# Pooled projections of latent layer 1 among the chunks of its gated linear attention, passed through memory

### What does this kernel compute?

```python
def multiscale_pool(u):             # u = zz['pool_x'], 512 wide, in 4 groups of 128
    ...
    for g, w in enumerate(POOL_WINDOWS):            # windows 2, 4, 8, 16
        lo = jnp.clip(t - w // 2, 0, L)
        hi = jnp.clip(t + w // 2, 0, L)
        cs = csum[..., g * POOL_GROUP:(g + 1) * POOL_GROUP]
        outs.append((jnp.take(cs, hi, axis=1) - jnp.take(cs, lo, axis=1)) / count)
    return (jnp.concatenate(outs, axis=-1) - uf).astype(u.dtype)

def pool_branch(zz, pool_w, pool_scale):
    pooled = multiscale_pool(zz['pool_x']).reshape(B, L, len(POOL_WINDOWS), POOL_GROUP)
    mixed = jnp.einsum('blgi,gio->blgo', pooled, pool_w).reshape(B, L, POOL_WIDTH)
    return mixed * pool_scale * jax.nn.silu(zz['pool_gate'])

merged = g_mla * (y_mla @ w_bm) + g_pool * (y_pool @ w_bp) + g_gla * (y_gla @ w_bg)
```

### Which lines change?

The four px projections of layer 1 leave the pooled stage. Projection 0 takes the place of `keep_warm(6)` ahead of the transposes; 1, 2 and 3 take the place of the three `keep_warm(7)`, after the Y products of the chunks 2, 3 and 4. The stream of weights is reordered to match. ScalarE evacuates each into a staging slot and spills it (256 KB each); in the pooled stage it issues four DMAs that bring them back into `pX`, and pooling waits for the DMA in place of the evacuation. GpSimd's counts of `low` shift by four tiles.

```diff
+        px = [tile for g in range(4) for tile in cols(w, (l,), ("px", l, g), B2["px"] + g * P, 1)]
+            out += fill[0:8] + px[0:1] + fill[8:11] + px[1:2] + fill[11:12] + px[2:3] + mq[0:1] + px[3:4] + mq[1:2]
+            out += fill[12:]
...
+EARLY_POOLED = {2: 1, 3: 2, 4: 3}
...
@@ TensorE
                 if l == 1:
-                    keep_warm(6)
+                    pooled_projection(0)
                 pe.wait_ge(*E.next("decayed_keys", 2))
...
                 for c in OWN_CHUNKS[l]:
-                    if l == 1 and c > 2:
-                        keep_warm(7)
                     pe.wait_ge(*E.next("chunk_operands"))
...
                     ins.then_inc(psum_full, 1)
+                    if l == 1 and c in EARLY_POOLED:
+                        pooled_projection(EARLY_POOLED[c])
...
-                for g in range(4):
-                    project_tile((("px", l, g), 0), ("px", l, g), own)
+                if l == 0:
+                    for g in range(4):
+                        pooled_projection(g)
@@ ScalarE
+                def pooled_projection(g, s):
+
+                    act.wait_ge(*staged(s))
+                    evac(("px", l, g), mRaw[:, s, CTX:TOK], n=SEQ, ahead=True)
+                    act.wait_ge(*E.own())
+                    act.dma_start(dram["spill"][FILLERS + g, :, CTX:TOK], mRaw[:, s, CTX:TOK])\
+                        .then_inc(sem(f"spilled{s}"), 16)
...
+                if l == 1:
+                    pooled_projection(0, 0)
...
+                    if l == 1 and c in EARLY_POOLED:
+                        pooled_projection(EARLY_POOLED[c], 1 - c % 2 if c < 4 else 1)
...
                 for g in range(4):
                     if g >= 2:
                         act.wait_ge(*E.next("pooled"))
-                    high()
-                    act.wait_ge(*E.written("px", l, g))
...
-                        act_(pX[:, x0 + 280:x0 + 792], ps[:, 0:SEQ], ACT.Copy).then_inc(*E.read("px", l, g))
+                        act.dma_start(pX[:, x0 + 280:x0 + 792], dram["spill"][FILLERS + g, :, CTX:TOK])\
+                            .then_inc(sem(f"pooled_reloaded{g}"), 16)
@@ GpSimd
-                low(24)
+                low(24 if l == 0 else 28)
...
                 for g in range(2):
-                    low(1)
-                    pool.wait_ge(*E.taken("px", l, g))
+                    if l == 0:
+                        low(1)
+                    pool.wait_ge(*(E.next(f"pooled_reloaded{g}", 16) if l else E.taken("px", l, g)))
...
-                low(5)
+                low(5 if l == 0 else 3)
```

More of the change, by code:

```diff
@@ L115, in stream_plan @@
         mq = cols(w, (l,), ("mq", l), B2["q"], 2)
-        out += fill[0:12] + mq + fill[12:]
+        px = [tile for g in range(4) for tile in cols(w, (l,), ("px", l, g), B2["px"] + g * P, 1)]
+        if l == 0:
+            out += fill[0:12] + mq + fill[12:]
+        else:
+            out += fill[0:8] + px[0:1] + fill[8:11] + px[1:2] + fill[11:12] + px[2:3] + mq[0:1] + px[3:4] + mq[1:2]
+            out += fill[12:]
         for h in (0, 4):
@@ L120, in stream_plan @@
         out.append((("ukv", l), "mla_w_ukv_2", (l,), None, np.r_[ukv.ravel(), ukv.ravel() + 64]))
-        for g in range(4):
-            out += cols(w, (l,), ("px", l, g), B2["px"] + g * P, 1)
+        if l == 0:
+            out += px
         for f in range(0, KT, 2):
@@ L1478, in query, with pooled_projection @@
                     project_tile((("mq", l), t), ("mq", l, t), own)
+                def pooled_projection(g):
+                    project_tile((("px", l, g), 0), ("px", l, g), own)
                 for i in range(FILL_DECAYS[l]):
@@ L2072, in fill @@
                     E.made[f"spilled{s}"] = E.made.get(f"spilled{s}", 0) + 1
+                def pooled_projection(g, s):
[4 more added lines that the diff above has]
+                        .then_inc(sem(f"spilled{s}"), 16)
+                    E.made[f"spilled{s}"] = E.made.get(f"spilled{s}", 0) + 1
                 def query(t):
@@ L2168, in _ @@
                         act.wait_ge(*E.next("pooled"))
-                    high()
-                    act.wait_ge(*E.written("px", l, g))
-                    ps = cols("px", l, g)
                     x0 = (g % 2) * (TOK + 32)
                     if l == 0:
+                        high()
+                        act.wait_ge(*E.written("px", l, g))
+                        ps = cols("px", l, g)
                         act_(pX[:, x0 + 8:x0 + 8 + CTX], ps[:, 0:CTX], ACT.Copy)
@@ L2951, in stepped @@
                         dve.wait_ge(*E.own())
-                    dve.wait_ge(*E.taken("px", l, g))
+                    dve.wait_ge(*(E.next(f"pooled_reloaded{g}", 16) if l else E.taken("px", l, g)))
                     u = pX[:, (g % 2) * (TOK + 32):(g % 2 + 1) * (TOK + 32)]
@@ L3231 @@
     out = nc.dram_tensor("out_x", (P, KT, SEQ), f32, kind="ExternalOutput").ap()
-    dram["spill"] = nc.dram_tensor("spilled_projections", (FILLERS, P, TOK), f32, kind="Internal").ap()
+    dram["spill"] = nc.dram_tensor("spilled_projections", (FILLERS + 4, P, TOK), f32, kind="Internal").ap()
     dram["values"] = nc.dram_tensor("neighbourhood_values", (SEQ, 512), f32, kind="Internal").ap()
```

### Where does the old version spend its time?

How to read it: one execution, slowest core, us unless ns; L and a number is a source line. 1 busy time by engine, 2 the same in 40 slices (tenths; PEclk the granted TensorE clock), 3 DMA queues, 4 the chain that set the end, 5 groups by cost and what they waited for, 6 DMA issues and landing times.

```text
span 2938.6 us, 37519 instructions
## 1 busy us (share of the span) xinstructions
PE 2803.2 (95%) x15438; PEld 2097.7 (71%) x15438; DVE 1038.2 (35%) x1481; ACT 898.5 (31%) x1365; POOL 614.9 (21%) x295
## 2 busy tenths in 40 slices
PE   6999899999989999999999999999998999999998
PEld 4857777788744333338899567999997878577886
DVE  3436503411341111113375543411135076645114
ACT  5222533422331111104333244211134333344223
POOL 1302031144310000002221002322222241005443
PEclk9999999999999999999999999999998999999999
DMA  6243031122389999992122002111132231003222
GB/s 257 72 197 155 1 137 80 44 100 98 131 333 422 422 422 422 422 421 108 74 76 94 20 1 94 65 65 58 58 115 115 72 109 67 29 4 133 97 90 101
DMA packets 65217, 424.72 MB, mean 145 GB/s; under 512 B 6897, under 2 KB 6897, under 8 KB 18737
## 3 DMA queue, kind: packets, MB, share of 16 engines
q1 hardware_dynamic: 52992, 378.56, 32.8%
q0 software_dynamic: 3664, 24.67, 2.2%
q10 hardware_dynamic: 8416, 19.40, 1.8%
HBM read 405.56 MB, written 17.04 MB: 144 GB/s over the span
## 4 chain that ended last, share of the span: by engine, by line
PE 79%; DMA 8%; DVE 6%; ACT 4%; issue 2%; POOL 1%; SPq 0%; ACTq 0%; DVEq 0%; POOLq 0%
PE psum L700 76%; DMA ring<-in_weights 5%; PE psum L703 3%; DMA late_slots<-in_weights 2%; DVE small L2291 1%; ACT arena L1778 1%; ACT arena L1756 1%; ACT hidden_high L1747 0%; DVE arena L2749 0%; POOL weight_parts L3000 0%; DVE merged_low L2354 0%; ACT hidden L1741 0%; DMA arena<-in_t_count 0%; DVE hidden L2247 0%; ACT weight_parts L1702 0%
## 5 line engine op out<-in xcount | busy, mean ns | idle before, releaser
L700 PE MATMUL psum<-hidden_high,weight_parts 128*128 128x384 f32 (+2 forms) x3296 | 863.7, 362 | 23.1 <-DVE hidden_low L2243 8.3
L3000 POOL TENSOR_TENSOR weight_parts<-ring,weight_parts 128x1024 fp32r<-128x1024 f32 x218 | 546.1, 2507 | 1226.8 <-ACT weight_parts L1702 1226.7
L700 PEld LDWEIGHTS psum<-hidden_high,weight_parts 128*128 128x128 f32 x3296 | 601.5, 189 | 96.9 <-issue 14.6
L700 PE MATMUL psum<-hidden_low,weight_parts 128*128 128x384 f32 (+2 forms) x2160 | 650.3, 361 | 1.2 <-DVE merged_low L2354 0.7
L1702 ACT ACTIVATE weight_parts<-ring 128x1024 fp32r<-128x1024 f32 x218 | 230.5, 1059 | 1016.9 <-PE psum L700 984.9
L700 PE MATMUL psum<-arena 128*64 128x128 f32 (+8 forms) x2992 | 448.1, 358 | 10.1 <-DMA arena<-in_weights 6.5
L700 PEld LDWEIGHTS psum<-hidden_low,weight_parts 128*128 128x128 f32 x2160 | 399.4, 189 | 42.9 <-issue 2.5
L700 PEld LDWEIGHTS psum<-arena 128*64 128x64 f32 (+3 forms) x2992 | 253.7, 155 | 165.1 <-issue 130.2
L1756 ACT ACTIVATE arena<-psum 128x512 f32<-128x512 f32 (+4 forms) x224 | 159.7, 720 | 391.5 <-PE psum L700 374.9
L2372 DVE TENSOR_TENSOR arena<-arena,psum 128x512 f32<-128x512 f32 (+1 forms) x72 | 55.9, 777 | 493.1 <-PE psum L700 492.3
L700 PE MATMUL psum<-ring,arena 128*64 128x512 f32 (+1 forms) x792 | 193.4, 600 | 14.8 <-DMA ring<-in_weights 13.1
(11 more groups left out here) (297 smaller groups left out, 2433.3 us busy)
## 6 DMA issues: line engine op xcount, KB each, us to landing
ring<-in_weights SPq DMA_DIRECT2D x260, 1024.0 KB, 6.9
late_slots<-in_weights SPq DMA_DIRECT2D x48, 1024.0 KB, 15.6
arena<-in_weights SPq DMA_DIRECT2D x48, 1024.0 KB, 17.4
spilled_projections<-arena ACTq DMA_DIRECT2D x14, 384.0 KB, 2.3
arena<-spilled_projections ACTq DMA_DIRECT2D x3, 1536.0 KB, 13.7
residual<-in_acts SPq DMA_DIRECT2D x4, 768.0 KB, 8.3
arena<-in_bias POOLq DMA_DIRECT2D x1, 3072.0 KB, 11.6
arena<-in_t_count POOLq DMA_DIRECT2D x2, 1536.0 KB, 10.4
```

The lines of the kernel that those rows point to most:

```text
L700: return nc.tensor.matmul(o, lhsT, rhs, start=start, stop=stop)
L3000: G_.tensor_tensor(parts[:, i % 2, 1, :], tile_at(t), parts[:, i % 2, 0, :], ALU.subtract).then_inc(*E.sig("tile_split"))
```

### How long did it take before?

| | |
|---|---|
| median of 3 runs | 2940.76 us (2940.03 to 2942.37) |
| the profiled execution | 2940.52 us, its span 2938.6 us |
| TensorE (PE) busy | 2803.2 us, 95% of the span |
| TensorE weight loads (PEld) | 2097.7 us, 71% |
| VectorE (DVE) | 1038.2 us, 35% |
| ScalarE (ACT) | 898.5 us, 31% |
| GpSimd (POOL) | 614.9 us, 21% |
| the chain that ended last, by engine | PE 79%, DMA 8%, DVE 6%, ACT 4% |
| mean granted TensorE clock | 0.983 of full speed |

### What did the forecast say?

TensorE's full beat was taken to bound the GLA chunks, GpSimd's place in line the pooled stage. The terms +3.9 + 6.1 - 6.2 = +3.8 us on the profiled 2940.52 gave 2944.3 us, range 2938 to 2950.

### What happened to the run time?

About level: a run takes 0.21% more time than it did.

The changed kernel took 2950.82 us (median of 9 runs, 2946.2 to 2955.7), the kernel before 2943.17 us in the same comparison (9 runs, 2940.03 to 2948.17). The two medians are 7.65 us apart. The ratio worked out from all runs, which is not the quotient of the two medians, is 1.0021, 95% interval [1.0012, 1.003]: some 6 us slower, at the edge of what a measurement of this kernel can tell. The profiled execution has a span of 2944.2 us, 5.6 more than the 2938.6 of before.

What follows compares the result with a forecast made beforehand.

Steps and rivals of the forecast that it cites:

- rival 3: Shared memory port slows chunks (2.1 us in each of two) and pooled stage (2.4 us): +6.6, 2950.9 us; chance 0.19.
- GLA, px 0: Ahead of the transposes: the longer tile and ScalarE's evacuation and spill delay everything until chunk 2 by 3.9 us.
- GLA, chunks: Chunks with px 1, 2, 3: PE's beat becomes 16.72 us, costing 1.7 + 2.2 + 2.2 = 6.1 us.
- Pooled stage: Four px tiles leave, but the MLA branch tile waits behind both poolings: gain 6.2 us, and not 22.
- the clock: Pooled stage: after PE's idle time, one loss at the 1.2 GHz level, charged at 1.8 us.
- Rival 1: Pooled stage: px 0 reload not last to land, pooling starts at 2653.1; gain 10.1 us, time 2940.4; chance 0.20.
- Rival 2: Pooled stage is short as well: poolings unshared, PE resumes at 2669.3; gain 12.3 us, time 2938.2; chance 0.08.
- rival 4: Pooled stage gives what its tiles are worth: 22 us off, 10 added, time 2928.8; chance 0.03.
- Port, in the pooled stage: Part of rival 3: a second low passes VectorE's branch parts in the pooled stage, 2.4 us more.

Runs made afterwards that it cites:

- x3: Kernel before, with keep_warm(12) in place of keep_warm(6) ahead of the transposes and of keep_warm(7) ahead of chunks 3 to 5, no early px tiles: 2955.32 us, ratio 1.0033.
- x11: x8 with px 0 back at the head of the pooled stage and six dummies again ahead of the transposes: 2941.47 us, ratio 0.9988.
- x4: Changed kernel with px tiles 1, 2 and 3 cut to two of their three products (16 matmuls): 2949.44 us, ratio 1.0012.
- x10: Changed kernel with 55 dummy products between the two gate tiles and the MLA branch tile: 2946.95 us, ratio 1.0008.
- x2: Changed kernel with the reloads of px 0 and 1 requested ahead of the two 1 MB gate reloads: 2948.78 us, ratio 1.0011.
- x1: Changed kernel with the pooled stage reordered: branch splits ahead of poolings, two GpSimd low parts ahead of pooling 0: 2941.99 us, ratio 0.9989.
- x8: x1 with the low of the tile behind the branch between GpSimd's poolings, and px 2 and 3 requested before waits for later tiles: 2938.4 us, ratio 0.9976.
- x6: Changed kernel with 48 dummy products between the two gate tiles and the MLA branch tile: 2949.51 us, ratio 1.0014.

### Why was the prediction right, step by step?

The forecast was +3.8 us on the profiled execution, and that showed +5.6. As a time, 2944.3 was predicted with a range up to 2950, and 2950.82 measured, 0.8 over its end; but the forecast is a sum on top of 2940.76, and the kernel before itself came out at 2943.17 in the comparison. The ratio of 1.0021 on 2940.76 gives 2946.9, at the upper end of the forecast's own 2941.5 to 2947. That 2950.82 lies next to the 2950.9 of rival 3 is chance: rival 3 adds 10.4 us to the kernel before, and the trace shows 5.6. The mechanism was the one foretold, and one term of the sum was mis-sized.

- *GLA, px 0: +3.9 predicted, +3.94 in the trace.* x3 splits it in 2.1 (TensorE) and 1.8 (ScalarE), x11 gives the whole back when px 0 leaves.
- *GLA, chunks: +6.1 predicted, +6.1 in the trace.* Beats of 16.72 three times. x3 shows TensorE's share, x4 that VectorE stands at 16.5 to 16.6 right behind. (The prediction's 14.52 + 2.1 is 16.62 and not 16.65, a margin of 0.10 and not 0.07 a chunk; in the trace VectorE's operands were ready 1.7 us ahead each time.) Rival 3's decision in the chunks (VectorE over 17.8) did not come, but the price of a `low` did: the exponents beside it took 3.38 us.
- *Pooled stage: 6.2 predicted, 4.2 in the trace.* This is the mis-sized term. Less the 9.89 us, px 0 landed at 2658.16 and not 2657.0 (1.2 lost); pooling 1 took 7.04 and not 6.5 (0.5 lost); PE resumed 6.96 behind it and not 7.6 (0.6 won). Together the branch tile started 1.0 us late. The fourth piece is the clock: from the branch tile to the mixing it took 19.30 us against 16.51 before, a loss of 2.8 where I had charged 1.8. x10 shows this loss alone: 8.59 falls to 5.83.
- *Rival 1 (the counts decide).* The first pooling was released by the px reload, so it is false for the change. x2 makes it true, and TensorE resumes 0.8 us earlier and not 4: the transfer that is made to wait, the gate reload, feeds the same tile.
- *Rival 2 and rival 4.* PE stood still for 23.9 us (forecast 23) and neither came. x1 and x8 show that the stage can be short, but only in another order.
- *Port, in the pooled stage.* That a second `low` passes VectorE's branch parts (rival 3) did not happen in the change, where the parts took 4.64 us; in x11 its like did, with 7.37.

The clock: PE's idle time of 3.24 us in x6 cost as much as 23.92 in the change, 4.74 in x8 cost 2.2 (7.95 against the 5.76 of the earlier trace rows) and 0.62 in x10 next to nothing. The granted clock in the windows above is 0.50, the 1.2 GHz level. The branch tile of x2, behind 23.09 us of idle time, takes 7.34 us, a full microsecond less than the 8.59 of the change. The rows of the granted clock show where that comes from. It rises again in these windows of 1 us, first the change, then x2:

```profile
2692.00:2693.00 1.00, 1.00 (x5) 0.83 (x4) 0.97 (x2) 0.00 (x0) 0.00 (x0) 0.81 0.00 0
```
```profile
2689.00:2690.00 1.00, 1.00 (x4) 0.79 (x3) 0.96 (x2) 0.00 (x0) 0.00 (x0) 0.66 0.00 0
```

A mean of 0.81 puts the rise at 2692.4, 6.1 us after PE had started again; in x2 it comes at 2689.7, 3.3 after. Half of that time, 3.0 and 1.7 us, is about what the tile lost (2.8 and 1.6). Why the clock came back sooner in x2 is left open.

### What carries over to other kernels?

A dummy product is worth its own time and no more: a real tile in its place brings a `high`, a `low`, a PSUM area and an evacuation, each in a queue that something else waits for. Before tiles are taken out of a late stage, follow what the first tile behind the gap waits for; here 22 us of TensorE's work left and 4 were won, and a mere change of order in the queues gave 13 us on top. A transfer or operation that is moved ahead makes another late: look whether the one passed feeds the same tile.

### What did the runs show that I had not expected?

- One `low` of GpSimd (2.55 us) beside a VectorE operation with a single SBUF input of 128x2048 made it take 3.38 us in place of 1.22 (in chunk 2 of the kernel before too, at 2422.66), while a 128x512 operation with one of its inputs in PSUM kept its 0.69 (kernel before, 2686.47, beside the `low` from 2684.81 to 2687.25). The Trainium skill's GPSIMD Engine Reference, section 8, names VectorE's instructions with two SBUF inputs or in a 2-port mode for this contention; no row shows the mode of this one, and a single input was not enough to escape. The price was 2.2 us, near the length of the `low`.
- Two reloads of 0.25 MB requested behind two of 1 MB on the same queue landed 14.1 us after their issue (the change), and requested ahead of them after 3.1 (x2), while the two large ones then took 14.4 in place of 10.0. So in both kernels the transfers landed in the order in which they were requested. The Trainium skill's DMA: Bandwidth & Descriptors, section on queues, rings and completion order, says that a DMA engine takes the descriptors of one ring in order, and warns that DMAs of one issuing engine need not complete in order; the two traces agree with the first and show no case of the second.
- The loss of clock behind a wait of TensorE did not grow with the wait: 1.6 to 2.8 us over the 5.76 of the earlier trace rows, for waits of 3.2 to 24.2 us, in no order: 2.65 behind 3.24 (x6), 1.6 behind 23.09 (x2). It went with the time that the granted clock stayed at 0.50 once TensorE ran again.
